# Five edits of order and place in a two-layer attention / S5 step on one core

**Profiler page.** How to read it: one execution, slowest core, us unless ns; L and a number is a source line. 1 busy time by engine, 2 the same in 40 slices (tenths; PEclk the granted TensorE clock), 3 DMA queues, 4 the chain that set the end, 5 groups by cost and what they waited for, 6 DMA issues and landing times.

```text
span 1109.4 us, 18584 instructions
## 1 busy us (share of the span) xinstructions
PE 1057.1 (95%) x7426; PEld 825.4 (74%) x7426; DVE 766.9 (69%) x1206; ACT 542.2 (49%) x762; POOL 226.7 (20%) x382
## 2 busy tenths in 40 slices
PE   2999899999999999999999989999999989999996
PEld 2777677777777777777777768888787877878885
DVE  2665585766576667766788866369997997476664
ACT  5343545444433344445444465566758376454442
POOL 1010330432043403320233240200221322100000
PEclk9999999999999999999999989999998999999999
DMA  9999968999799979995799986977583958764552
GB/s 378 419 419 420 372 262 318 354 352 344 282 342 403 363 278 346 333 369 183 285 370 352 340 323 235 283 220 250 194 266 105 305 195 298 287 249 163 189 197 95
DMA packets 62406, 325.61 MB, mean 293 GB/s; under 512 B 8208, under 2 KB 14992, under 8 KB 30192
## 3 DMA queue, kind: packets, MB, share of 16 engines
q1 hardware_dynamic: 42944, 267.93, 64.4%
q0 software_dynamic: 12176, 45.33, 11.9%
q10 hardware_dynamic: 7200, 11.16, 2.8%
HBM read 296.04 MB, written 28.34 MB: 292 GB/s over the span
## 4 chain that ended last, share of the span: by engine, by line
PE 75%; DVE 12%; DMA 6%; ACT 3%; issue 2%; POOL 1%; SPq 0%; DVEq 0%; ACTq 0%; POOLq 0%
PE ps L852 20%; PE ps L854 19%; PE ps L853 19%; PE ps L717 5%; DMA early<-in_wada 4%; DVE wlo L1535 4%; PE ps L975 2%; DVE sb L1651 2%; PE ps L736 2%; DVE sb L1663 2%; DMA araw<-in_wadag 1%; DVE t L1648 1%; PE ps L791 1%; PE ps L774 1%; ACT whi L1136 1%
## 5 line engine op out<-in xcount | busy, mean ns | idle before, releaser
L1535 DVE TENSOR_TENSOR wlo<-raw,whi 128x1024 fp32r<-128x1024 f32 x284 | 347.0, 1225 | 235.0 <-ACT whi L1136 230.4
L1136 ACT ACTIVATE whi<-raw 128x1024 fp32r<-128x1024 f32 x284 | 299.3, 1058 | 399.4 <-PE ps L854 368.4
L852 PE MATMUL ps<-whi,xhi 128*128 128x512 f32 x1136 | 461.8, 407 | 13.8 <-DVE wlo L1535 11.8
L853 PE MATMUL ps<-wlo,xhi 128*128 128x512 f32 x1152 | 451.8, 392 | 0.0
L854 PE MATMUL ps<-whi,xlo 128*128 128x512 f32 x1136 | 445.7, 392 | 0.0
L852 PEld LDWEIGHTS ps<-whi,xhi 128*128 128x128 f32 x1136 | 214.7, 189 | 90.8 <-issue 21.2
L854 PEld LDWEIGHTS ps<-whi,xlo 128*128 128x128 f32 x1136 | 214.4, 189 | 47.4
L853 PEld LDWEIGHTS ps<-wlo,xhi 128*128 128x128 f32 x1152 | 218.0, 189 | 40.9
L717 PE MATMUL ps<-araw,cT 128*32 128x512 f32 x512 | 61.5, 597 | 0.8 <-DMA araw<-in_wadag 0.8
L1663 DVE TENSOR_TENSOR sb<-sb,t 128x128 f32<-128x128 f32 x140 | 49.4, 357 | 4.6
L1553 DVE TENSOR_TENSOR xlo<-ps,xhi 128x512 fp32r<-128x512 f32 x40 | 27.4, 688 | 15.0 <-ACT xhi L1157 14.7
(11 more groups left out here) (233 smaller groups left out, 1077.1 us busy)
## 6 DMA issues: line engine op xcount, KB each, us to landing
raw<-in_w SPq DMA_DIRECT2D x144, 1024.0 KB, 6.8
araw<-in_wadag SPq DMA_DIRECT2D x64, 1024.0 KB, 9.1
early<-in_wada SPq DMA_DIRECT2D x20, 1024.0 KB, 19.0
araw<-in_wada SPq DMA_DIRECT2D x12, 1024.0 KB, 16.8
btab_scratch<-bs ACTq DMA_DIRECT2D x32, 256.0 KB, 6.5
ctab_scratch<-ce POOLq DMA_DIRECT2D x16, 512.0 KB, 8.4
btab<-btab_scratch SPq DMA_DIRECT2D x16, 512.0 KB, 4.3
ctab<-ctab_scratch POOLq DMA_DIRECT2D x16, 512.0 KB, 4.7
```

The lines of the kernel that those rows point to most:

```text
L852: mm(acc, xhi[:, kt, st], hi[:, k], start=kt == 0, stop=False)
L853: mm(acc, xhi[:, kt, st], wlo[:, slot, k0 % 2, k], start=False, stop=False)
L1136: af(whi_at(k).rearrange("p k c -> p (k c)"), src, ACT.Copy).then_inc(s_hi, 1)
L1535: tt(wlo[:, slot, k % 2].rearrange("p k c -> p (k c)"), src, whi_at(k).rearrange("p k c -> p (k c)").bitcast(F32), ALU.subtract).then_inc( ...
```

**Starting point.**

| what | value |
|---|---|
| three timed runs, median | 1109.95 us (1106.69 to 1114.34) |
| profiled execution, its time | 1111.23 us |
| its span, first to last instruction | 1109.4 us |
| mean granted clock | 0.989 |
| PE busy | 1057.1 us (95%) |
| DVE / ACT / POOL busy | 766.9 / 542.2 / 226.7 us |
| DMA | 325.61 MB, mean 293 GB/s |

**Task.**

```
for i in range(2):
    shift, scale, gate = split(silu(cond) @ w_ada + b_ada, 3)
    h = rmsnorm(x, g) * (1 + scale) + shift
    if i == 0:
        q, k, v, z = split(h @ w_in, 4)           # w_in: 2048 x 8192
        o = neighbourhood / context attention(q, k, v, cache, rpb)
        x = x + gate * ((o * silu(z)) @ w_out)
    else:
        u, z = split(h @ w_in, 2)                 # w_in: 2048 x 4096
        y = gelu(S5 forward + S5 backward + d * u)
        y = y * sigmoid(y @ w_glu + b_glu)
        x = x + gate * ((y * silu(z)) @ w_out)
y = rmsnorm(x, final_norm_g)
```

**Patch.**

1. In the early stage DVE's queue has `split(k + 1)` ahead of `modulated(0, c)` instead of behind it.
2. The attention inputs of the first group of heads were issued by POOL behind quarter 0, after unit 19. They now stand inside quarter 1, behind the load for quarter 2's B table, after the last early tile has been used.
3. The last four gate-row chunks all stand behind the last unit of block 19 (two of them stood behind its fourth unit). The last two get buffers of their own at 176 K and 188 K, where attention's tiles were, and wait for the end of attention.
4. The broadcast of the first gate's rows goes from behind quarter 6 to behind quarter 11.
5. Blocks 24 to 26 are evacuated by Copy; block 27 by Silu, and behind it the other three blocks get their Silu in place, two instructions of 128x1536. DVE's first product with y waits for these.

```diff
+N_LATER = 4 * KT
...
+        araw_l = [at(f"araw_l{i}", [P, CK * BN], x) for i, x in enumerate((176 * K, 188 * K))]
...
+        def later_slot(n):
+            if n >= N_LATER - 2:
+                return araw_l[n % 2][:], s_araw[2 + n % 2], 1
+            return araw[:, n % 2], s_araw[n % 2], (N_EARLY + E_SLOTS - 1) // E_SLOTS + n // 2 + 1
...
-                        if n >= 2:
+                        dst, landed, _ = later_slot(n)
+                        if n >= N_LATER - 2:
+                            sp.wait_ge(s_og, 8)
+                        elif n >= 2:
                             sp.wait_ge(s_ada1, n - 1)
...
                     b_inputs(n + 1)
+                if n == 1:
+                    pool.wait_ge(s_ada0, N_EARLY)
+                    attention_inputs(0)
                 pool.wait_ge(s_parc, 16 * (n + 1))
...
                 quarter(3 * hb)
-                if hb == 0:
-                    pool.wait_ge(s_wused, 20)
-                    attention_inputs(hb)
                 if hb == 2:
                     gate_rows(0)
                     gate_bias(1)
-                    gate_load(0)
...
                 quarter(3 * hb + 2)
+                if hb == 3:
+                    gate_load(0)
...
                 if ada_beside(b) and u % 4 == 3:
-                    for c in (u // 2 - 1, u // 2):
+                    for c in (u // 2 - 1, u // 2) if b < B_IN1 - 1 else range(4 * (u // 7)):
...
                         for st in range(NS):
-                            af(WA[:, st, c0:c0 + BN], ps[:, acc_bank(b) + st], ACT.Silu).then_inc(s_evA, 1)
+                            func = ACT.Silu if b == B_GLU - 1 else ACT.Copy
+                            af(WA[:, st, c0:c0 + BN], ps[:, acc_bank(b) + st], func).then_inc(s_evA, 1)
+                    if b == B_GLU - 1:
+                        wait_evacuated(act, B_GLU - 2)
+                        for st in range(NS):
+                            z = WA[:, st, 0:c0]
+                            af(z, z, ACT.Silu).then_inc(s_silu, 1)
...
                     if w == 0:
                         wait_evacuated(dve, B_GLU - 1)
+                        dve.wait_ge(s_silu, NS)
...
                     early_columns(c)
+                    split(k + 1)
                     if c % 2 == 0:
                         modulated(0, c)
-                    split(k + 1)
                     low(0, c)
```

More of the change, by code:

```diff
@@ L352, in build @@
         s_raw = [sem(f"raw_in{i}") for i in range(4)]
-        s_araw = [sem(f"araw_in{i}") for i in range(2)]
+        s_araw = [sem(f"araw_in{i}") for i in range(4)]
         s_hi, s_lo, s_wused = sem("w_hi"), sem("w_lo"), sem("w_used")
@@ L359, in build @@
         s_growout, s_gatein = sem("gate_rows_stored"), sem("gate_in")
+        s_silu = sem("z_silu")
         s_evA, s_evV = sem("acc_evacuated_act"), sem("acc_evacuated_dve")
@@ L491, in _ @@
                             sp.wait_ge(s_ada0, N_EARLY - 1 + n)
-                        sp.dma_start(araw[:, n % 2], d["wadag"][n // KT, :, n % KT]).then_inc(s_araw[n % 2], 16)
+                        sp.dma_start(dst, d["wadag"][n // KT, :, n % KT]).then_inc(landed, 16)
             sp.wait_ge(s_fin, 1)
@@ L946, in modulation @@
                             pe.wait_ge(s_adasb, EARLY + n // KT - 1)
-                        pe.wait_ge(s_araw[n % 2], 16 * ((N_EARLY + E_SLOTS - 1) // E_SLOTS + n // 2 + 1))
-                        ada_tile(n % KT, araw[:, n % 2]).then_inc(s_ada1, 1)
+                        src, landed, count = later_slot(n)
+                        pe.wait_ge(landed, 16 * count)
+                        ada_tile(n % KT, src).then_inc(s_ada1, 1)
             def s5_transposed(w):
```

**Forecast.** TensorE, nearly never idle, was taken as the bound, so only holes or half-clock stretches could be won. The parts' 0 + 2.0 + 1.9 + 0.8 + 4.0 = 8.7 us came off 1111.2, giving 1102.5; range 1097.5 to 1109.

**Outcome.** Run time went down by 0.8%.

The changed kernel took 1102.26 us (median of 6 runs, 1101.48 to 1102.69) against 1109.86 for the kernel before beside it (6 runs, 1106.69 to 1115.29): 7.6 us less by the medians and 8.6 by the means, ratio 0.992, 95% interval 0.9898 to 0.9942. A second series gave 1102.05 against 1110.94, ratio 0.9927 (0.991 to 0.9944). The forecast was 1102.5. The profiled execution took 1102.69, span 1100.9 against 1109.4.

The account below looks back on a forecast made before the run.

Parts of the forecast that it names:

- (b): Boundary after block 19: the clock stays full there too, worth 1.9 us, giving 1100.6; chance 0.10.
- (c): Early stage: the time won at part 1's holes is kept, 2.2 us, giving 1100.3; chance 0.06.
- a full clock elsewhere: Place not named: the other way to a time under 1098.9 us; no size or chance of its own.
- `par` in the full stretch: Part 2: loading `par` (128 KB) while the DMA engines are full costs 0.3 us at 420 GB/s.
- the wait that I took for fixed: Part 4: PE's wait of 0.77 us for a gate-row chunk at 354.52 goes, gain 0.8.
- The table load: Part 5, at 838.36: a load ahead of four copies PE waits for goes, so PE starts 1.28 us sooner.
- the clock: Part 5, behind the hole ahead of unit 209's small products: the fall to half clock goes, gain 3.3 us.
- rival (a): The clock fall at 845 us stays, or comes from a neighbouring stretch: 1105.8; chance 0.20.
- The term of -0.6 for block 27: Part 5: two in-place Silu delay a Gelu PE waits for, by 1.1 us; net loss 0.6, bounds 0 and 1.2.
- rival (e): Scan stage, units 197 to 235: more clock falls, about 3.3 us each, slower from the second additional one; chance 0.07.
- three things that I had named as making the prediction wrong: Unit 20 starting before 126, clock falls in other places than before, or PE's new block 27 wait over 2 us.

Follow-up runs that it names:

- part 4 alone: The kernel before with only the gate-row broadcast moved three quarters later: 1109.89 us against 1110.49, ratio 0.9995.
- part 5 alone: The kernel before with only Copy in blocks 24 to 26 and Silu in place behind block 27: 1107.05 us against 1110.26, ratio 0.997.
- part 1, 2, 3 or 4 alone: The kernel before with only that one part of the change: ratios to the kernel before 1.0007, 0.9982, 0.9982 and 0.9995.
- one table load is back: The changed kernel with block 25 evacuated by Silu again: 1104.51 us, ratio to the kernel before 0.9948.
- the only version clearly faster than the changed kernel: The changed kernel with the third column's backward hy copies moved from GpSimd to ScalarE: 1100.76 us against 1102.05 for the changed kernel.

**Why the prediction was right.**

| part | predicted | in the profile | alone, by ratio (interval), us |
|---|---|---|---|
| 1 | 0 | +0.2 | +0.8 (-0.7 to +2.3) |
| 2 | -2.0 | -2.35 | -2.0 (-3.4 to -0.6) |
| 3 | -1.9 | -2.15 | -2.0 (-3.6 to -0.4) |
| 4 | -0.8 | -0.94 | -0.6 (-1.9 to +0.9) |
| 5 | -4.0 | -3.32 | -3.3 (-4.7 to -2.0) |
| sum | -8.7 | -8.56 | -7.1 |

The column in the middle is from one pair of profiles. The last column is the ratio less one, times 1110.3, the median before in those runs (1110.5 for part 4); the intervals of parts 1 and 4 take in 0.

That 1102.5 met 1102.26 so closely is in part luck. The sum was taken off one execution of 1111.2, 1.3 above the median of the kernel before, and the gain by the medians was 7.6 in the first series and 8.9 in the second, where 8.7 was forecast. Within part 5 two terms were off, as told below. The chance of 0.19 for a time under 1098.9 was also too high for its own terms: it needs (b) and (c) together, which had 0.10 and 0.06, or a full clock elsewhere, which had no chance of its own.

**Part 1.** Right, and shown both ways: the gain at columns 2 to 6 turned into waits for early tiles (1.66 at 77.95).

**Part 2.** Right in the mechanism: no hole is left between units 22 and 23. The size, read from one execution, is not fixed: the hole ahead of unit 23 is 1.06 to 2.30 in the five profiles without this part, 1.75 in the mean, and 20 to 24 takes 15.15 to 16.35 there against 13.89 to 14.04 with it. For `par` in the full stretch I had set 0.3; unit 20 is 0.19 later, within its scatter.

**Part 3.** Right in size. The hole came out at 1.95 instead of 1.7, and the second one grew from 1.25 to 2.01; in exchange PE's transposes took 1.50 instead of the 2.26 of the earlier trace rows. Rival (b) was mis-sized: a full clock at the boundary occurred in three profiles and is worth 0.2 to 0.5, not 1.9. I had let DVE hide a third of it; DVE hides nearly all.

**Part 4.** Right in the median, though the profiles give twice as much; the wait that I took for fixed was 0 to 2.5 us in the six profiles that have the broadcast in its old place.

**Part 5.** The table load (1.28 predicted, 1.21 seen) and the clock (3.3, seen 3.15) were right, and rival (a) is refuted by eight profiles of eight. The table loads are 18 instead of 23: five fewer, as predicted, from a count (25 and 20) that was two too high. The drain of about 1.38 us that the Trainium skill (ScalarE: Activation LUTs, What ACT_TABLE_LOAD costs) adds to each load did not show at this place: one load less moved the hole by 1.21 to 1.22, a little under the load's own 1.28, and a hole of 0.63 was left. The term of -0.6 for block 27 failed. Its wait was 0.76, not 1.1 (two Silu of 128x1536 took 2.86, not 3.1), and net it cost nothing that these profiles resolve: unit 216 to 246 takes a mean of 106.6 us in the four profiles without the in-place Silu and without a fall there (106.88, 106.83, 106.21, 106.63), and 106.6 in three with it (106.72, 106.07, 107.06). In its place stands a fall of the clock near 892 in the changed kernel: 107.7 is the mean of the four such profiles (107.92, 108.63, 107.00, 107.38), 1.1 more; the single values of the two kinds nearly touch. That is the first step of rival (e), and one of the three things that I had named as making the prediction wrong: the clock did fall in a place where it had not before. It cost a third of the 3.3 that I had set for such a fall, so the time held. Most of the difference is its length, 3.41 us instead of 6.83: a fall of 3.41 cost 1.6 at unit 209, and in unit 223 it takes as much (6.2 us instead of 4.6). That less is left behind fits DVE as the slower engine there, but was not tested by itself. Such a fall needs no in-place Silu: part 4 alone, which has none, shows one too (894.65 to 898.07).

The spread between runs is part 5's as well, as far as it was seen: 8.1 us over 35 runs before, 3.1 over 11 with part 5 alone, 4.7 to 7.7 with part 1, 2, 3 or 4 alone, 1.2 and 1.9 for the changed kernel (6 runs each), 4.2 when one table load is back. The numbers of runs differ, but the standard deviations say the same: 1.8, 0.9, 1.4 to 2.0, 0.5 and 0.7, and 1.6. The falls of 3.41 or 6.83 at this place make at most 3.15 of that, and the waits of parts 2 and 4 differ by 1.2 and 2.5 between executions; where the rest of the 8 us comes from stays open. Why the same hole of 2 us near 890 is followed by half clock in some executions and not in others was not settled either.

**What to carry to other kernels.**

Price a hole with the clock behind it, but only where PE is the slower engine: a half clock of 3.41 us was worth 1.6 at unit 209, about 1.1 near 892 and 0.2 at the boundary, where VectorE sets the pace. Where DMA was full from end to end, an earlier start of compute was worth nothing, and the end of that stage showed it before anything was built. Look for instructions of one shape with two durations: here they led to GpSimd's copies, and to the only version clearly faster than the changed kernel.

**What was not expected of the hardware.**

- VectorE and GpSimd hold each other up by 0.8 to 0.9 us an instruction, each the other, on sums and copies that take 0.2 to 1.2 by themselves.
- How long the half clock lasts past the start differs between executions of the same place: 6.83 us in four profiles and 3.41 in two behind holes of 1.84 to 1.87.
